# Query tiles as plain fp32 products between wide tiles, and rates on alternating row halves

**Profiler page.** The page is one execution under the profiler, slowest core; times in us unless marked ns, Lnnn a source line. Parts: engine busy times, 40 slices in busy tenths (PEclk is TensorE's granted clock), DMA queues, the critical chain, the costliest instruction groups (busy, mean ns, idle before and its releaser), DMA issues. The chain is left out here.

```text
span 736.7 us, 18350 instructions; the slowest of 8 cores (724.8 to 736.7 us)
## 1 busy us (share of the span) xinstructions
PE 664.3 (90%) x7978; PEld 615.1 (83%) x7978; DVE 315.7 (43%) x764; ACT 237.9 (32%) x470; POOL 147.7 (20%) x244
## 2 busy tenths in 40 slices
PE   4889998999999979998986899999966799999995
PEld 4779988899999977666776799999855799999995
DVE  3721025135434231558696354664533315555301
ACT  5521114234435134542433234334211033333101
POOL 2857634331213130000001000000000004444100
PEclk9999798999999989999898588999997999999998
DMA  8945622231101219822243800000002928887820
GB/s 235 296 138 178 187 71 76 69 88 44 58 29 59 89 51 261 248 86 86 86 133 91 307 15 4 4 5 4 4 8 76 328 78 276 280 281 258 269 90 30
DMA packets 36487, 91.66 MB, mean 124 GB/s; under 512 B 5348, under 2 KB 13156, under 8 KB 36360
## 3 DMA queue, kind: packets, MB, share of 16 engines
q1 hardware_dynamic: 32664, 80.69, 34.7%
q0 software_dynamic: 2560, 8.39, 3.6%
q10 hardware_dynamic: 1184, 1.42, 0.7%
HBM read 88.93 MB, written 4.28 MB: 127 GB/s over the span
## 5 line engine op out<-in xcount | busy, mean ns | idle before, releaser
L182 PE MATMUL ps<-pj_xl,pj_wh 128*128 128x344 f32 (+7 forms) x432 | 143.0, 331 | 14.1 <-DVE pj_xl L793 12.3
L183 PE MATMUL ps<-pj_xh,pj_wh 128*128 128x344 f32 (+7 forms) x432 | 138.2, 320 | 2.3 <-issue 2.2
L184 PE MATMUL ps<-pj_xh,pj_wl 128*128 128x344 f32 (+7 forms) x432 | 138.3, 320 | 1.7 <-issue 1.7
L182 PEld LDWEIGHTS ps<-pj_xl,pj_wh 128*128 128x128 f32 x432 | 85.0, 197 | 19.9 <-issue 14.8
L176 POOL TENSOR_TENSOR pj_wl<-pj_wt,pj_wh 128x512 fp32r<-128x512 f32 x52 | 69.1, 1335 | 152.2 <-ACT pj_wh L688 150.0
L184 PEld LDWEIGHTS ps<-pj_xh,pj_wl 128*128 128x128 f32 x432 | 85.3, 197 | 3.4 <-issue 3.4
L183 PEld LDWEIGHTS ps<-pj_xh,pj_wh 128*128 128x128 f32 x432 | 85.2, 197 | 2.3 <-issue 2.1
L2083 PE MATMUL ps<-de_n,de_wt 128*128 128x138 f32 x704 | 83.2, 280 | 0.0
L2083 PEld LDWEIGHTS ps<-de_n,de_wt 128*128 128x128 f32 x704 | 83.1, 189 | 0.0
L688 ACT CAST pj_wh<-pj_wt 128x512 fp32r<-128x512 f32 x52 | 31.5, 617 | 107.3 <-PE ps L184 89.8
L2083 PE MATMUL ps<-de_a,de_wt 128*128 128x138 f32 x352 | 42.7, 280 | 0.0
(11 more groups left out here) (316 smaller groups left out, 1080.7 us busy)
## 6 DMA issues: line engine op xcount, KB each, us to landing
de_wt<-in_w_up SPq DMA_DIRECT2D x44, 512.0 KB, 4.8
pj_wt<-in_w_in SPq DMA_DIRECT2D x52, 256.0 KB
de_wt<-in_w_down SPq DMA_DIRECT2D x16, 512.0 KB, 4.7
bkv<-in_w_in SPq DMA_DIRECT2D x12, 512.0 KB, 5.1
md_more<-in_w_in SPq DMA_DIRECT2D x12, 512.0 KB, 3.8
wo<-in_w_out SPq DMA_DIRECT2D x8, 512.0 KB, 12.9
aa<-in_xT SPq DMA_DIRECT2D x6, 516.0 KB, 9.0
wb<-in_wbr SPq DMA_DIRECT2D x4, 768.0 KB, 14.2
```

The costliest lines, as they stand in the source:

```text
L182: nc.tensor.matmul(out, wh, xl, start=start, stop=False)
L183: nc.tensor.matmul(out, wh, xh, start=False, stop=False)
L184: return nc.tensor.matmul(out, wl, xh, start=False, stop=stop)
```

**Starting point.**

| | before |
|---|---|
| three runs, us | 740.56, 743.88, 759.32 |
| profiled execution, us | 738.51 |
| its span (slowest core), us | 736.7 |
| spans of the cores, us | 724.8 to 736.7 |
| TensorE busy | 664.3 us (90%) |
| VectorE busy | 315.7 us (43%) |
| ScalarE busy | 237.9 us (32%) |
| GpSimd busy | 147.7 us (20%) |
| granted clock, mean | 0.939 |
| DMA moved | 91.66 MB |

**Task.**

```python
xn = rmsnorm(x, norm_mix)
h = xn @ w_in            # columns: A (RWKV-7), B (stick-breaking), C (dilated), gates
q_b, k_b, v_b = split(h_B)      # 256 columns each, 2 tiles of 128
q_c, k_c, v_c = split(h_C)      # 384 columns each, 3 tiles of 128
w_log = -softplus(-(w0 + tanh(lw) @ w2)) - 0.5
a = sigmoid(a0 + la @ a2)       # these two are the "rates"; lw, la: 64 columns each
o_a = rwkv7(...); o_b = stick_breaking(...); o_c = dilated_mixture(...)
x = x + (sum_b sigmoid(gate_b) * (o_b @ w_branch_b)) @ w_out
x = x + conv_ffn(rmsnorm(x))
```

**Change tried.** The query tiles are computed from the unsplit weights, as they land in their room, and from an unsplit copy of the 138 columns of `x` times `norm_mix`, which GpSimd writes into room of `cv`, `ck` and `oc` that is free until later. Casts and subtractions of these tiles are dropped, and a room of such a tile comes free when its products are done. Tiles 16 and 11 change places, so that each query tile stands between two wide ones. In the middle stage the rates alternate between the two row halves, 0 to 63 and 64 to 127, and TensorE waits for ScalarE once per pair.

```diff
-ORDER = [13, 14, 15, 16, 11, 12, 22, 17, 25, 18, 21, 19, 24, 20, 23, 9, 3, 6, 0, 4, 7, 1, 5, 8, 2, 10]
+ORDER = [13, 14, 15, 11, 16, 12, 22, 17, 25, 18, 21, 19, 24, 20, 23, 9, 3, 6, 0, 4, 7, 1, 5, 8, 2, 10]
+NARROW = (11, 12, 17, 18, 19)
+FIRST = 6
+SPLIT = [m for m, (n, _) in enumerate(HALF_AT) if ORDER[n] not in NARROW]
+SPLIT_NO = {m: i for i, m in enumerate(SPLIT)}
...
+        xw = lambda k: g.cv[:, k * W:(k + 1) * W] if k < 6 else g.ck[:, 0:W] if k == 6 else g.oc
...
                 def weights(m):
-                    if m >= ROOMS:
-                        eng.wait_ge(s["wl"], m - ROOMS + 1)
                     n, h = HALF_AT[m]
+                    if m - ROOMS in SPLIT_NO:
+                        eng.wait_ge(s["wl"], SPLIT_NO[m - ROOMS] + 1)
+                    elif m >= ROOMS:
+                        eng.wait_ge(s["mm"], made(FINAL[n - 2], h))
...
-                    if m == 2 * ORDER.index(B_Q) + 5:
+                    if m == 2 * FIRST + 3:
...
-                        eng.wait_ge(s["ev"], FINAL[3] + 1)
+                        eng.wait_ge(s["ev"], FINAL[4] + 1)
...
                 def weights(m):
-                    eng.wait_ge(s["wh"], m + 1)
+                    if m not in SPLIT_NO:
+                        return
+                    i = SPLIT_NO[m]
+                    eng.wait_ge(s["wh"], i + 1)
                     low(eng, half(wl, m), wt[:, m % ROOMS], half(wh, m)).then_inc(s["wl"], 1)
...
+                columns = g.par[:, col:col + KT].rearrange("p (k a) -> p k a", a=1)
+                eng.tensor_tensor(g.cv[:, 0:6 * W].rearrange("p (k n) -> p k n", n=W), g.avt[:, 0:6, W0:T], columns[:, 0:6].broadcast_to([P, 6, W]), ALU.mult).then_inc(s["xw"], 1)
+                for k in (6, 7):
+                    eng.tensor_scalar(xw(k), xs(k)[:, W0:T], g.col("norm_mix", k), None, ALU.mult).then_inc(s["xw"], 1)
                 eng.wait_ge(s["inv"], 3)
                 eng.wait_ge(s["lt"], 2)
+                eng.wait_ge(s["xw"], 3)
...
-                        eng.wait_ge(s["wl"], HALF_NO[n, h] + 1)
+                        if ORDER[n] in NARROW:
+                            eng.wait_ge(s["xw"], 3)
+                            r = HALF_NO[n, h]
+                            eng.wait_ge(s_wt[r % ROOMS], 16 * (r // ROOMS + 1))
+                        else:
+                            eng.wait_ge(s["wl"], SPLIT_NO[HALF_NO[n, h]] + 1)
                         for k in range(HK * h, HK * h + HK):
+                            if ORDER[n] in NARROW:
+                                mm = nc.tensor.matmul(g.ps[:, b, 0:W], wt[:, HALF_NO[n, h] % ROOMS, k % HK, :], xw(k), start=(k == 0), stop=(k == KT - 1))
+                                continue
                             mm = product(nc, g.ps[:, b, 0:m], (wh[:, n % 2, k, :], wl[:, n % 2, k, :]), (xh[:, k, c0:c0 + m], xl[:, k, c0:c0 + m]),
                                          k == 0, k == KT - 1)
...
             def _(eng):
                 def weights(m):
+                    if m not in SPLIT_NO:
+                        return
                     weights_free(eng, m)
...
-RATE_OF = [(p, 1, c) for p in range(PAIRS) for c in range(3)] + [(p, 0, c) for p in range(PAIRS) for c in range(3)]
+RATE_OF = [(p, what, c) for p in range(PAIRS) for c in range(3) for what in (1, 0)]
...
-                    if r >= 2:
-                        eng.wait_ge(s["sig"], r - 1)
+                    if r >= 2 and r % 2 == 0:
+                        eng.wait_ge(s["sig"], r)
```

More of the change, by code:

```diff
@@ L425, in stage_project @@
                  "wh", "wl", "mm", "ev", "ma", "mix", "chain", "achain", "pt", "ln2", "cb", "idx", "ch", "kb", "vb", "qz", "vt", "vn", "qs", "qx", "ql", "qsp", "qc", "qo", "qg", "qa",
-                 "tr", "ta", "av", "os", "ot", "ob", "mb", "tv", "te", "bz", "bx", "bl", "braw", "bsp", "run", "bs", "arg", "bat", "bam", "pv", "pb", "zp", "xg")
+                 "tr", "ta", "av", "os", "ot", "ob", "mb", "tv", "te", "bz", "bx", "bl", "braw", "bsp", "run", "bs", "arg", "bat", "bam", "pv", "pb", "zp", "xg", "xw")
         s = {n: g.sem(f"pj_{n}") for n in names}
```

**Outcome.** The edit saved 1.0% of the run time.

The changed kernel takes 735.8 us, median of six runs, where the kernel before takes 742.84 us in as many. The ratio of the two, with runs that one die's clock had slowed left out, is 0.9899, with a 95% interval of 0.986 to 0.9938: 1.0% faster.

What follows compares the result with a forecast made beforehand. The prediction took TensorE to set the pace where the change acts. Query tiles 3.2, order with clock 2 and rates 4 us made 9 us off 743.9, so 735 us, range 728 to 743.

Steps and rivals of the forecast that it cites:

- The products of the query tiles: Projection: five query tiles of eight products each save 0.10 us a product, 4.0 us, of which 3.2 us stay.
- The wait for the scans: Sample attention: one narrow tile's 0.8 us gain goes into the 2.7 us wait for VectorE's scans.
- this by itself brings nothing: Query tiles: ScalarE and GpSimd lose ten casts and ten subtractions, but mostly wait for TensorE, so no gain.
- The order: Projection: alternating query and wide tiles removes the short tile's wait; 1 us, and 1 us more of clock.
- the short tiles: Projection, 60 to 80 us: two query tiles side by side, gathers between their subtractions; TensorE idles 2.2 us.
- The clock: Projection: the new order brings 1 us more through TensorE's clock, which was 0.84 in 60 to 80 us.
- The rates: Middle stage: nine pairs on alternating row halves fall from about 1.3 to 0.7 us each, 5.4 us; 4 us stay.
- 1.5 off for ScalarE and DMA together: Middle stage: ScalarE's wait and DMA, share 1.09 at 280 to 300 us, take back perhaps 1.5 us of 5.4.
- the way to a slower kernel: Gathers delay the wide tile's subtraction, TensorE's clock halves, middle stage awaits gate weights: gains and 3 us lost, 747 us.

**Why the time came out as predicted, and where the steps missed.**

The kernel went from 742.84 to 735.8 us, and 735 was predicted, as 9 us less than 743.9. That it came so near is in part luck, as terms of the sum missed in opposite directions: 5.2 us were predicted for the projection (plain products of the query tiles and their new order), which is 7.7 us shorter in the mean of the cores, and 4 us for the rates, which give nothing. So the main cause of the shorter time is the projection: fewer and shorter matmuls for the query tiles, and 3.6 us less lost to TensorE's lower clock. The changed kernel with the rates put back took 734.25 us, a ratio of 0.9875 to the kernel before, against 0.9899 for the whole change.

**The products of the query tiles: right, with a little less than counted.** 4.0 us were predicted from 0.34 us for three split matmuls and 0.24 for a plain product in two instructions. The stretch with just one such tile and no waits went from 10.21 to 9.46 us, so five tiles are worth about 3.7. Taken the other way, the four stretches from tile 15 to the A tiles got 6.7 us shorter, and without their idle time and their time lost to the clock 3.0.

**The wait for the scans: wrong, 0.8 us too pessimistic.** One query tile stands ahead of a wait of 2.7 us for VectorE's scans in the sample attention, and its gain was to go into that wait. It stayed a wait of 2.6 us instead of growing to 3.5. ScalarE had cast tile 19's weights in the middle of that chain; rows of ScalarE, core 1, before:

```profile
111.79 1.06 ACT L703 ACTIVATE aa<-aa 128x1024 f32<-128x1024 f32 x1 [2.71 <-DVE aa L874]
112.76 0.19 ACT L704 ACTIVATE abn<-abn 128x8 f32<-128x8 f32 x1
112.85 1.12 ACT L688 CAST pj_wh<-pj_wt 128x512 fp32r<-128x512 f32 x2
113.88 1.06 ACT L708 ACTIVATE aa<-aa 128x1024 f32<-128x1024 f32 x1
```

and after, core 2:

```profile
104.15 1.06 ACT L728 ACTIVATE aa<-aa 128x1024 f32<-128x1024 f32 x1 [2.71 <-DVE aa L899]
105.11 0.19 ACT L729 ACTIVATE abn<-abn 128x8 f32<-128x8 f32 x1
105.34 1.06 ACT L733 ACTIVATE aa<-aa 128x1024 f32<-128x1024 f32 x1
```

The two casts are gone, and the two long activations start 1.19 us apart instead of 2.09, so the chain got shorter by 0.9 us, at least as much as TensorE's work beside it. The prediction said of the dropped casts that "this by itself brings nothing", as ScalarE mostly waits; on this chain it didn't. This is read from the timelines: no run put the casts alone back.

**The order: the sum near, the mechanism another.** 2 us were predicted, half of them by a shorter wait for subtractions at the gathers and half by clock. The idle time from tile 15 to tile 22 is 2.1 us before and 2.2 after. In it the wait for subtractions did shrink, from 1.6 to 1.2 us, but pauses for which the profile names no wait grew from 0.3 to 1.1. Such a pause was also more than half of the 2.2 us of idle time in 60 to 80 us that the prediction put down to the short tiles; core 1, before:

```profile
71.85 0.33 PE L184 MATMUL ps<-pj_xh,pj_wl 128*128 128x138 f32 x1 [1.24 <-issue]
```

The exchange of tiles 16 and 11 by itself gives nothing that can be measured (ratio 0.9986, 0.9951 to 1.002, with split products). It keeps the plain products from costing: with these in the old order, two plain tiles in a row held their rooms until their products were done, tile 22's weights came too late, and the kernel took 740.34 us (ratio 0.9968), with 29.5 us from tile 15 to tile 22 instead of 22.4. On cores without the unnamed pauses it is 26.0 instead of 20.4.

**The clock: mis-sized.** 1 us was predicted. From the end of tile 15 to the A tiles, 6.2 us were lost to the lower clock before and 2.5 after, so 3.6 us were won. In the two stretches behind tile 17 the plain products win it whatever the order: 4.0 us before, 1.7 in the changed kernel, 1.0 with the old order; all four kernels that were run with plain products lose 1.0 to 1.7 us there, all four with split ones 3.4 to 4.2. Ahead of tile 22 it takes the new order as well: 2.1 us are lost before, 0.9 in the changed kernel, and 4.7 with plain products in the old order. So over the four stretches the old order loses 5.7 us, nearly as much as the kernel before. Behind tile 17 the clock is low around the stop of 2.6 us and after it; stretches of the changed kernel, core 2 (length, busy us and instructions of TensorE, its weight loads, VectorE, ScalarE and GpSimd, clock, DMA share, GB/s):

```profile
105.00:110.00 5.00, 5.00 (x36) 5.00 (x35) 2.28 (x6) 2.62 (x6) 0.00 (x0) 1.00 0.68 212
110.00:115.00 5.00, 2.39 (x16) 2.13 (x14) 4.86 (x6) 1.24 (x2) 2.72 (x2) 0.88 0.01 2
113.00:114.00 1.00, 0.00 (x0) 0.00 (x0) 1.00 (x1) 0.00 (x0) 0.88 (x1) 0.89 0.00 0
114.00:115.00 1.00, 0.52 (x3) 0.52 (x3) 0.97 (x3) 0.00 (x0) 0.00 (x0) 0.50 0.00 0
115.00:120.00 5.00, 5.00 (x22) 5.00 (x22) 1.53 (x4) 1.43 (x3) 0.00 (x0) 0.50 0.17 55
120.00:125.00 5.00, 5.00 (x36) 4.93 (x35) 0.50 (x1) 2.37 (x5) 2.58 (x2) 0.94 0.95 203
```

Here the clock falls still during the stop, before TensorE is back at work at 114.48 us, and it is 0.50 in all of 115 to 120 us although TensorE is busy throughout. In the kernel before, core 1, it was at 1.00 until TensorE was back at 123 us and at 0.50 from 125 to 131. Why less is lost there with plain products isn't shown.

**The rates: the step that failed.** 5.4 us were predicted for the pairs and 1.5 off for ScalarE and DMA together. The pairs gave 4.5: the rates run in 20.7 us instead of 25.2. But TensorE then asks for the gate weights (what the gate products among and behind the rates are made from) sooner than they land. These loads are queued behind three copies of the dilated windows (120, 504 and 2040 KB) from an input to an output, which no engine waits for and which the same DMA engines read and write; one load took 21.9 us to land, and TensorE waited for it. Seven cores wait over 3 us, and the clock falls behind the wait; from the last rate to the last gate product 95.0 us pass instead of 88.8, so 6.2 us are lost where 4.5 were won. With the copies queued behind later weights the slowest load lands in 8.8 to 11.3 us instead of 17.5 to 22.2 (over the eight cores), the wait goes away, that stretch takes 87.8 us and the kernel 726.35 us. The same move on the kernel before changes nothing (ratio 0.9993), though its slowest load took 13.7 to 19.4 us as well: it was not asked for so soon. So it is the meeting of shorter rates and early copies that costs. The DMA share of 1.09 in the profile before was the sign, and the prediction put it at a fraction of the 1.5 us. It named the combination, a wait and then a lower clock, but only as the way to a slower kernel.

The Trainium skill, "TensorEngine Tiling (Array Packing)", Key Properties, says that tiles of the array work independently, weight loads and products in parallel. The trace agrees: two products of 64 rows on different row halves take 0.85 us together, on the same half 1.42.

The Trainium skill, "DMA: Bandwidth & Descriptors", Issuing engines are not separate DMA queues, says that all DMAs end on the same 16 engines and interleave, whoever issued them. The runs agree, for copies and loads that were all issued by SyncE: copies that no engine waits for delayed weights that TensorE did wait for (the slowest load landed after 22.2 us with them in front, after 11.3 without).

**What to carry to other kernels.**

Before shortening TensorE's work in a stretch where DMA is near full, look at when each transfer it will ask for lands, and queue stores and copies that nobody waits for behind the loads that somebody does: here this was worth 1.2% after the change and nothing before it. A weight tile that is used as it landed gives its room back only with its last product, so such tiles are put between long ones. Work dropped from an engine that mostly waits can still count if it stood inside a chain of another engine's. Before idle time is put down to a wait, look at what the profile names for it: here more than half of 2.2 us had no named cause, and a mean over all cores mixed such pauses with what the change did.

**What the runs showed of the hardware.**

- fp32r matmuls of 138 columns follow each other at 0.11 us, of 344 columns at 0.16 us in the timeline before: 60% fewer columns save only 30% of the time. A plain fp32 product of 138 columns, in two instructions, takes 0.24 us, less than three split ones (0.34).
- Plain fp32 products on alternating row halves: four instructions in 0.85 us instead of 1.42.
- A load of 512 KB took up to 22.2 us from issue to landing with 2664 KB of copies queued ahead of it, and up to 11.3 us with the copies moved behind; the median was 3.7 and 4.1 us on core 2.
- With the unnamed pauses, matmuls that otherwise follow each other at 0.16 us started 1.45 us apart (73.89 and 75.34 us, with the old order). The cause is open.
- A stop of TensorE of 2.6 us for a semaphore was followed by 5 us at a clock of 0.50, that is 1.2 GHz, and one of 5.7 us by at least as much, though matmuls came without gaps again. So a stop costs more than it lasts: in the middle stage 4.0 us more idle time came with 2.9 us more lost to the clock.
